# Weight-block differences of a feed-forward layer in another order, and first squares and weights of the next stage ahead of its last block product

**Profiler page.** How to read it: one execution, slowest core, us unless ns; L and a number is a source line. 1 busy time by engine, 2 the same in 40 slices (tenths; PEclk the granted TensorE clock), 3 DMA queues, 4 the chain that set the end, 5 groups by cost and what they waited for, 6 DMA issues and landing times.

```text
span 2539.8 us, 36841 instructions
## 1 busy us (share of the span) xinstructions
PE 2377.6 (94%) x13845; PEld 1890.6 (74%) x13845; DVE 1606.2 (63%) x2449; ACT 1100.4 (43%) x1986; POOL 754.0 (30%) x851
## 2 busy tenths in 40 slices
PE   7999899999999898999999799989999899899998
PEld 6777788777577665777877688879989797555555
DVE  3333277787564786487777666762067643588888
ACT  4444344444321575344445333341145401267776
POOL 7654400000007003400000644435742276411112
PEclk9999999999999899999999899999999999899999
DMA  4111223332323000332331211112210022389998
GB/s 136 53 56 50 80 79 117 116 89 78 104 88 99 18 1 7 111 83 83 116 116 43 71 51 43 46 55 67 83 42 26 26 92 87 134 290 366 362 364 300
DMA packets 267748, 268.46 MB, mean 106 GB/s; under 512 B 13258, under 2 KB 198437, under 8 KB 267603
## 3 DMA queue, kind: packets, MB, share of 16 engines
q1 hardware_dynamic: 263075, 254.04, 31.2%
q0 software_dynamic: 4528, 12.44, 1.9%
HBM read 256.24 MB, written 10.21 MB: 105 GB/s over the span
## 4 chain that ended last, share of the span: by engine, by line
PE 67%; DVE 16%; ACT 6%; DMA 5%; issue 5%; POOL 2%; SPq 0%; DVEq 0%; POOLq 0%; ACTq 0%
PE psum L2865 12%; PE psum L2868 12%; PE psum L2869 12%; DMA ex_tile<-in_w_down 5%; PE psum L1539 2%; PE psum L2503 2%; PE psum L2569 2%; ACT w_hi L2964 2%; PE psum L872 2%; PE psum L1254 2%; PE psum L874 2%; DVE w_lo L2982 2%; PE psum L873 2%; PE psum L1317 1%; PE psum L1309 1%
## 5 line engine op out<-in xcount | busy, mean ns | idle before, releaser
L2865 PE MATMUL psum<-x_hi,w_hi 128*128 128x264 f32 (+2 forms) x1560 | 527.2, 338 | 20.9 <-DVE x_lo L785 7.2
L2868 PE MATMUL psum<-x_lo,w_hi 128*128 128x264 f32 (+2 forms) x1560 | 517.9, 332 | 0.0
L824 POOL TENSOR_TENSOR w_hi<-ring_tile,one 128x256 fp32r<-128x256 f32 (+1 forms) x284 | 235.9, 858 | 461.0 <-PE psum L2869 429.5
L2869 PE MATMUL psum<-x_hi,ring_tile_lo 128*128 128x264 f32 (+2 forms) x1096 | 340.7, 311 | 0.0
L2865 PEld LDWEIGHTS psum<-x_hi,w_hi 128*128 128x128 f32 x1560 | 296.1, 190 | 55.9 <-issue 21.1
L2868 PEld LDWEIGHTS psum<-x_lo,w_hi 128*128 128x128 f32 x1560 | 296.3, 190 | 27.6 <-issue 1.2
L828 POOL TENSOR_TENSOR ring_tile_lo<-ring_tile,w_hi 128x256 fp32r<-128x256 f32 (+1 forms) x284 | 294.8, 1065 | 8.1
L2869 PEld LDWEIGHTS psum<-x_hi,ring_tile_lo 128*128 128x128 f32 x1096 | 208.1, 190 | 11.2
L2869 PE MATMUL psum<-x_hi,w_lo 128*128 128x512 f32 (+1 forms) x528 | 202.4, 383 | 0.0
L2865 PE MATMUL psum<-w_hi,hid_hi 128*128 128x512 f32 x448 | 176.4, 394 | 13.0 <-DVE w_lo L2982 13.0
L2964 ACT ACTIVATE w_hi<-ring_tile 128x1024 fp32r<-128x1024 f32 x128 | 130.8, 1050 | 123.2 <-PE psum L2869 112.5
(11 more groups left out here) (454 smaller groups left out, 5529.5 us busy)
## 6 DMA issues: line engine op xcount, KB each, us to landing
ring_tile<-in_mlp_w SPq DMA_DIRECT2D x128, 512.0 KB, 4.1
ex_tile<-in_w_gate SPq DMA_DIRECT2D x64, 512.0 KB, 12.4
ex_tile<-in_w_up SPq DMA_DIRECT2D x64, 512.0 KB, 12.0
ex_tile<-in_w_down SPq DMA_DIRECT2D x64, 512.0 KB, 12.0
ring_tile<-in_w_in SPq DMA_DIRECT2D x52, 512.0 KB, 3.8
ring_tile<-in_sb_w_qkv SPq DMA_DIRECT2D x24, 512.0 KB, 3.8
ring_tile<-in_nsa_w_kv SPq DMA_DIRECT2D x12, 512.0 KB, 3.8
ring_tile<-in_sb_w_o SPq DMA_DIRECT2D x8, 512.0 KB, 3.3
```

Source lines behind the costliest of these rows:

```text
L824: last = pool.tensor_tensor(hi[:, cols], raw[:, cols], one[:, :].broadcast_to([P, D // len(parts)]), ALU.mult)
L2865: upper = pe.matmul(dst, a_hi, b_hi, start=first, stop=False, skip_group_check=True)
L2868: pe.matmul(dst, a_hi, b_lo, start=False, stop=False, skip_group_check=True)
L2869: return pe.matmul(dst, a_lo, b_hi, start=False, stop=final, skip_group_check=True)
```

**Starting point.**

- profiled execution: 2541.81 us, its instructions span 2539.8 us
- TensorE busy (matmuls): 2377.6 us, 94% of the span
- VectorE, ScalarE, GpSimd busy: 1606.2, 1100.4, 754.0 us
- first feed-forward layer: about 318 to 656 us, four parts of 84.2 to 85.1 us
- second feed-forward layer: about 1059 to 1398 us, four parts of 84 to 85.8 us
- TensorE between second layer and next projection: 1397.8 to 1420.1 us, 8.6 us of them busy
- mean granted TensorE clock: 0.978 of full

**Task.**

```python
def sqrelu_mlp(x, w1, w2):
    h = jax.nn.relu(x @ w1)
    return (h * h) @ w2
...
        h = h + sqrelu_mlp(rms_norm(h, norm_gain[layer, 1]), mlp_w1[layer], mlp_w2[layer])
        if layer == N_A_LAYERS - 1:
            shared = nsa_shared_kv(h, kv_norm, nsa_w_kv, cmp_pos, cmp_w1, cmp_w2)
    return rms_norm(h, final_norm)
...
        u = rms_norm_2(h, g_mix[layer])
        z = jnp.einsum('bld,df->blf', u, w_in[layer])
```

**Change tried.** Four things change.

1. The differences are computed in another order and partly by another formula: T3 = B22 - B12 first (written over B12), then T2 = T3 + B11 (into `w2_turn`), both after hidden tiles 2 and 4; then both tiles of T1 = B22 - T2 (written over B11) at hidden tile 6, ahead of that tile's `lower`; T4 = B21 - T2 stays after the fourth product. There are eight turns in a part as before.
2. ScalarE does the activation-table load and the first two half-row squares of the next norm (and, after the second layer, the square of the meta rows) in the last part ahead of the upper parts of weights 20 and 21, instead of after them.
3. In the last part VectorE adds the first half of the sixth product to `h` between the lower parts of weights 20 and 21.
4. GpSimd splits the first weight tile of differential attention (into a tile of its own, `w2_first`) ahead of the roots of norms 5 and 6 instead of after them, and TensorE begins the first half of that projection when four of the five normalised token tiles are split; it waits for the fifth ahead of the second half.

```diff
+        w2_first = at("w2_first", [P, D], STAGE_AT + 102400, F32R)
...
@@ flow2_act(act, first=False)
+            if first:
+                act.preload_act_table_set(LN_EXP)
+                whole(6, QT)
+                act.wait_ge(norm_sq, squared(6, QT))
+                halves(range(2))
+                return
+            halves(range(2, QT))
             scaled(QT)
...
@@ flow2_dve
             dve.wait_ge(gain_in, 16)
-            residual(0)
             residual(1)
...
@@ df_parts
                 for c in range(2):
+                    if hd == n == 0 and c:
+                        pe.wait_ge(split_x, split_base(7))
...
+        def df_first_pool(pool):
+            pool.wait_ge(split_w, ff_no(2, 0))
+            split2_pool(pool, "df", 0, 0, SPLIT_BASE["df"], df_upper(0, 0))
...
-            pe.wait_ge(split_x, split_base(7))
+            pe.wait_ge(split_x, split_base(6) + 2 * QT)
             for _ in df_parts(pe, 0):
...
@@ ff_act(act, m, upd, early)
                 for q in range(len(PRODUCTS)):
+                    if f == FF_PARTS - 1 and q == 4:
+                        early()
...
+            def second_norm():
+                act.preload_act_table_set(LN_EXP)
+                first_squares(act, 2, H_BEFORE[2] - QT, range(2))
+            ff_act(act, 0, UPD, second_norm)
+            flow_act(act, 2, H_BEFORE[2] - QT, 2)
...
@@ ff_dve, hidden(f, j)
                 piece_lower(f, i, j % 2)
+                if j == 6:
+                    for c in range(2):
+                        turn(f, 1, c)
                 lower(f, j + SPLITS)
...
             def turn(f, c, n):
+                t = w2_turn[:, n, :]
+                if c == 3:
+                    b12 = ff_raw(dve, m, f, B12 + n)
+                    dve.tensor_tensor(b12, ff_raw(dve, m, f, B22 + n), b12, ALU.subtract).then_inc(ff_t, 1)
+                elif c == 2:
+                    dve.wait_ge(ff_t, T_0 + ff_part(m, f, 8) + FF_TURN[16 + n] + 1)
+                    dve.tensor_tensor(t, ff_slot(m, f, B12 + n), ff_raw(dve, m, f, B11 + n), ALU.add).then_inc(ff_t, 1)
+                elif c == 1:
+                    dve.wait_ge(ff_t, T_0 + ff_part(m, f, 8) + FF_TURN[12 + n] + 1)
+                    dve.wait_ge(split_w, ff_no(m, f, 8 + n) + 1)
+                    dve.tensor_tensor(ff_slot(m, f, B11 + n), ff_slot(m, f, B22 + n), t, ALU.subtract).then_inc(ff_t, 1)
+                else:
+                    dve.wait_ge(split_w, ff_no(m, f, 12 + n) + 1)
+                    dve.tensor_tensor(t, ff_raw(dve, m, f, B21 + n), t, ALU.subtract).then_inc(ff_t, 1)
...
                     hidden(f, j)
-                    if j in (4, 6):
-                        turn(f, 0, (j - 4) // 2)
-                for n in range(2):
-                    turn(f, 1, n)
+                    if j in (2, 4):
+                        turn(f, 3, j // 2 - 1)
+                        turn(f, 2, j // 2 - 1)
...
                     for n in range(2):
+                        if last and q == 4 and n:
+                            taken(f, 5, (0,))
                         lower(f, FF_TILES + SPLITS + 2 * q + n)
-                    if q in (1, 3):
+                    if q == 3:
                         for n in range(2):
-                            turn(f, 2 if q == 1 else 3, n)
+                            turn(f, 4, n)
...
+            df_first_pool(pool)
             flow2_pool(pool)
             df_pool(pool)
```

More of the change, by code:

```diff
@@ L621, in scaled, with halves @@
                 act.activation(xn[0:r, n % 2, :], h[0:r, t, :], ACT.Copy, scale=rstd[0:r, t:t + 1]).then_inc(norm_xn, 1)
[L623 to L628, removed]
+            def halves(tiles):
+                for t in tiles:
+                    act_t.inc(square(5, t, 0))
+                    act.wait_ge(act_step, act_t.value())
+            if first:
[5 more added lines that the diff above has]
+            halves(range(2, QT))
             scaled(QT)
@@ L680, in build_program, with flow_square @@
         HALVED = (1, 2, 4, 5, 7)
[L682 to L687, removed]
+        def flow_square(act, u, updated, t, c):
+                halves = u in HALVED
                 cols = slice(c * D // 2, (c + 1) * D // 2) if halves else slice(0, D)
@@ L694, in square, with first_squares, flow_act @@
                                       accum_out=ssq[:, c, t:t + 1])
+        def first_squares(act, u, updated, tiles):
+            for t in tiles:
+                act_t.inc(flow_square(act, u, updated, t, 0))
+                act.wait_ge(act_step, act_t.value())
+        def flow_act(act, u, updated=None, begun=0):
+            base, halves = norm_base(u), u in HALVED
+            if not begun:
+                act.preload_act_table_set(LN_EXP)
+            def square(t, c):
+                return flow_square(act, u, updated, t, c)
             if halves:
-                for t in range(QT):
-                    act_t.inc(square(t, 0))
-                    act.wait_ge(act_step, act_t.value())
+                first_squares(act, u, updated, range(begun, QT))
             if u in FF_NORMS:
@@ L3267, in turn, with taken @@
             def turn(f, c, n):
[L3268 to L3273, removed]
+                t = w2_turn[:, n, :]
[12 more added lines that the diff above has]
+                    dve.tensor_tensor(t, ff_raw(dve, m, f, B21 + n), t, ALU.subtract).then_inc(ff_t, 1)
+            def taken(f, q, which=(0, 1)):
                 n, rows = ((1, (0, 1)), (0, (2, 3)), (0, (0, 1)), (0, (0, 1)), (0, (2, 3)), (1, (0, 1)), (1, (2, 3)))[q]
@@ L3280, in taken @@
                 for c, t in enumerate(rows):
+                    if c not in which:
+                        continue
                     if q >= 3:
@@ L3294, in ff_dve @@
                     hidden(f, j)
-                    if j in (4, 6):
-                        turn(f, 0, (j - 4) // 2)
-                for n in range(2):
-                    turn(f, 1, n)
-                for q in range(len(PRODUCTS) - (leave if f == FF_PARTS - 1 else 0)):
+                    if j in (2, 4):
+                        turn(f, 3, j // 2 - 1)
+                        turn(f, 2, j // 2 - 1)
+                last = f == FF_PARTS - 1
+                for q in range(len(PRODUCTS) - (2 if last else 0)):
                     taken(f, q)
                     for n in range(2):
+                        if last and q == 4 and n:
+                            taken(f, 5, (0,))
                         lower(f, FF_TILES + SPLITS + 2 * q + n)
-                    if q in (1, 3):
+                    if q == 3:
                         for n in range(2):
-                            turn(f, 2 if q == 1 else 3, n)
+                            turn(f, 4, n)
+            if not leave:
+                taken(FF_PARTS - 1, 5, (1,))
+                taken(FF_PARTS - 1, 6)
         @block.vector
```

27 lines of the change are left out of this document (16 added, 11 removed).

**Estimate beforehand.** TensorE, busy 94% of the span, was taken as the bound, stalling 1.63 us per part for VectorE's `w_lo`. Terms 9.6 + 0 + 0.9 = +10.5 us on 2541.81 gave 2552.3, range 2545 to 2561.

**Outcome.** About level: a run takes 0.36% more time than it did.

The changed kernel took 2551.29 us in the median (2547.45 to 2555.53), the kernel before 2541.28 (2537.25 to 2546.45): ratio 1.0036, interval 1.0027 to 1.0046, so some 10 us slower. The forecast was 2552.3 with a range from 2545 to 2561. The profiled execution of the changed kernel took 2550.02 us (span 2548.2), that of before 2541.81 (2539.8).

A forecast was written before the change was run, and what follows sets the result against it.

The forecast's parts named there:

- The order of the turns: Hidden phase of each feed-forward part: two more turns ahead of weight 12 cost +1.2 us a part, +9.6 us over eight.
- The gaps of 0.81 and 0.53: VectorE's waits ahead of hidden tile 3 and weight 10's lower part: filled by turns, giving -0.81 and -0.47 a part.
- A T2 turn that waits for its T3: VectorE, hidden phase: each T2 turn waits for the T3 turn just ahead; two pairs cost +0.24 us a part.
- Two stops, "nearly 2 us" and "briefly": TensorE in each part: stops of nearly 2 us at the second product's last quarter and near 1 us at the third product.
- The clock as a rival: TensorE's clock falls once in each part at the longer stops: 1.8 us a fall, 14 us more, 2566; chance 0.08.
- The closed stall: Ahead of the third product: hidden-phase turns fill gaps and the 1.63 us stall vanishes, -13.0 and +0.9, 2529.7; chance 0.09.
- point of decision: Second part: the stall closes only if VectorE reaches `taken` by 455.5, 1.63 us before 457.15.
- Early squares: Last part of each layer: 0 us after layer 1 (-1.3 to +0.5); hidden after layer 2 with 0.6 us to spare.
- The split ahead of the roots: Behind layer 2, GpSimd's first weight split before the roots: +0.9 us in sum, bounds -3.1 to +3.4.
- the delay of the roots: Behind layer 2: the root of norm 5, and the steps from there to the projection, come 3.4 us later.
- The start on half of the tiles: First projection behind layer 2: TensorE need not wait for the last two of four splits, -1.87 us.
- the missing contention: Behind layer 2: VectorE's splits run without GpSimd's slowing, -0.6 us for the two that TensorE waits for.

**Why the prediction was right, point by point.**

**The order of the turns, +1.2 a part: right, +1.19.** The terms of the prediction's sum stand in the rows. A turn that fills no gap cost 1.13 (2.76 - 1.63) and two cost 2.28 (3.91 - 1.63), against 1.135 and 2.27. The gaps of 0.81 and 0.53 were filled. A T2 turn that waits for its T3 starts 1.25 us behind it (426.38, 427.63), 0.12 more than in the free pair. The Trainium skill, "VectorE: DVE Perf Modes", section "The DRAIN you can't avoid", found no extra cost for a semaphore between two instructions, and this 0.12 does not agree with that. The section also says that an instruction that is not held starts earlier, which the prediction left out and which the free pair's overlap of 0.08 agrees with. It is a small term here. The new order by itself gave all of the loss, and the rest of the change without it gave 1.0004.

**Two stops, "nearly 2 us" and "briefly": right in place, and this form mattered.** What failed is the size of the idle time, 2.34 in sum where 2.8 was said. The rest of the 1.19 does not stand in the idle column: of the windows' 1.19 only 0.70 is idle time and 0.49 is in "busy" (83.08 - 82.59). Matmuls start 0.23 apart, but the last one ahead of a stop is drawn as 0.40 busy, and the first ones behind it are drawn longer too (0.51 and 0.47). The distances of the starts, less 0.23 for each, give the whole. Before, the stop cost 1.80 (457.68 to 459.71) and the late start behind it 0.08: 1.88. After, the two stops cost 1.74 and 0.92, the late starts behind them 0.12 and 0.07, and the hold-up at 456.57, which the prediction did not have, 0.22: 3.07. The difference is the 1.19.

**The clock as a rival, 0.08: it did not happen, but it is real.** In the profiled executions none of the 16 stops of the changed kernel drew a fall, and none of the eight of 1.63; of the eight of 2.76 four did, and all of 3.91. The prediction reckoned with 1.8 us a fall; the fall behind the first 2.76 shown cost 0.21 x 8 = 1.7, the dearest one, behind the second 2.76, 3.0 (granted clock 0.62 over the 8 us). The change splits its delay into 1.58 and 0.76 and lost 1.2 a part, 9.5 in all; one stop of 2.76, 1.13 longer than before, lost 13.6. By the starts the two delays are alike, 3.1 and 3.0 us a part; what differs is their form, and behind it the clock. The intervals of the two ratios overlap (1.0025 to 1.0052 for the new order alone, 1.0034 to 1.0067 for the one stop), so that this cost 4 us is likely, not shown.

**The closed stall, the rival on the other side: not by this change, but by where turns stand.** The prediction's point of decision holds: with the T2 turns out of the run ahead of `taken` the stall is gone, -14.9 by the medians where 8 x 1.63 is 13.0. By the starts a stop costs 1.88, not 1.63, and eight of them 15.0.

**Early squares.** After layer 1 nothing, as forecast: the last block matmul moved from 655.78 to 660.69 and the keys' first matmul from 665.19 to 670.11, +4.91 and +4.92. After layer 2 they hid as worked out (VectorE's last weight split ended 6.30 us, the layer's shift, behind 1391.34; 1391.4 was said). But the prediction gave no price to what they bring behind layer 2 if GpSimd is free: 1.67 us, which the split ahead of the roots spends.

**The split ahead of the roots, +0.9: +1.27.** The term that was mis-sized is the delay of the roots, 3.4: the first norm-5 root stood 1.34 ahead of the layer's end and now stands 2.35 behind it, 3.69. The start on half of the tiles and the missing contention were -2.5 together, as forecast: from the first `x_lo` of the last four to the matmul 4.12 before and 1.66 after. The four `x_lo` without GpSimd beside them took 2.50 against 3.75, so a split beside GpSimd takes 0.31 more. Beside the 3.75 of before, GpSimd was at this:

```profile
1416.05 4.12 POOL L824 TENSOR_TENSOR w_hi<-ring_tile,one 128x256 fp32r<-128x256 f32 x4
```

Its four instructions took 4.12 there and 2.34 alone. Nine tenths of them lie in the 3.75 us; one after the other, these (2.1 alone) and the four splits (2.50) would need 4.6, so the two engines worked in part at the same time. The rule of the Trainium skill, "SBUF — State Buffer", section "SBUF: two separate sides", that one of the two holds the shared ports for its whole instruction and the other fully blocks, is too dear here, as the forecast took it.

**The total.** In the profiled executions, by starts on TensorE: +4.91 in layer 1, +0.01 behind it, -2.97 in the attention between the layers, whose instructions did not change, +4.35 in layer 2, +1.27 behind it and +0.8 in the rest: +8.4, the difference of the spans. Most of the 2.97 is the granted clock. From the keys' first matmul on, the same 40 matmuls took 1.88 us more in the profiled execution of before, at a granted clock of 0.90 for 1.00. Here are the windows of before, then of after:

```profile
665.19:684.34 19.15, 19.15 (x40) 8.48 (x41) 5.50 (x8) 0.57 (x1) 0.00 (x0) 0.90 0.15 44
```

```profile
670.11:687.38 17.27, 17.27 (x40) 7.71 (x41) 5.51 (x8) 0.58 (x1) 0.00 (x0) 1.00 0.17 48
```

The distance moves at two more places, by -2.1 (840.34 to 861.15 before, clock 0.69, and 0.82 after) and by +1.3 (981.33 to 1000.82 before, clock 0.91, and 0.75 after). Where the clock falls in this stretch differs from trace to trace; so I take the 2.97, and with less to show for it the 0.8, for the scatter of single executions (before ran from 2537.25 to 2546.45). The medians' +10.0 stand 0.5 from the forecast's +10.5.

**What to carry to other kernels.**

When an engine that runs in order is late at one point, count the instructions it issues between its last wait and that point: moving work to "earlier" helps only if it lands in a wait of that engine, and each such instruction that doesn't costs its full start-to-start distance on the engine behind it (here 1.13 us). Before putting a filler ahead of a chain of small steps (here a weight split ahead of roots), ask what the chain's first step waits for; what was won upstream (the early squares) can be spent there. And where TensorE must stop, two short stops drew no fall of the clock here, and one long stop of the same delay did in half of the parts. Read the price of a stop from the starts of the instructions, not from the idle column.

**What the runs showed of the hardware that was not expected.**

- In the profiled executions the granted clock fell behind none of the stops of 1.63 us, behind four of eight of 2.76 and behind all eight of 3.91; eight stops that grew by 2.28 cost 33 us, not 18.
- The idle column understates a stop: a pause shown as 0.76 us was 1.15 from start to start, 0.92 more than the usual 0.23.
- VectorE and GpSimd slowed each other (3.75 for 2.50 us, 4.12 for 2.34) but did not take turns: 4.6 us of work alone passed in 3.75.
